# Moving eight projection steps of each SSD group from the group boundary into the scan's slots

### What does this kernel compute?

```python
def token_mix(u, lw, lb, s_init, rows):
    proj = jnp.einsum('btd,de->bte', u, lw['w_in'])
    ...
    cm = jax.nn.silu(centred_dwconv(cm, ...))          # C; x and B likewise
    y_f, h_f = ssd_chunk_scan(xh, dt_f, a[0], bm, cm, s_init[2])
    y_b, h_b = ssd_chunk_scan(_flip(xh), _flip(dt_b), a[1], _flip(bm), _flip(cm), s_init[3])
    y = y_f + _flip(y_b) + xh * lw['ma_d'][:, None]
    ...
    yz = (y * jax.nn.silu(z)).reshape(b, t, MA_GROUPS, MA_INNER // MA_GROUPS)
    yz = rms_norm(yz, ...) * lw['ma_norm_w']
```

### What does the change do?

On TensorE the 8 steps at the start of each group go away, and each of the eight slots gets one step more. On ScalarE the eviction of the last lot (z1) of a group, and the rounding of the weight tile that follows, move from behind the opening of B and C to ahead of it, into the end of the group before, ahead of the sigmoid table's load.

```diff
-        SLOT = (8, 8, 8, 7, 6, 5, 3, 3)
+        SLOT = (9, 9, 9, 8, 7, 6, 4, 4)
...
                 for g in range(G):
-                    fill(8)
                     for half in range(2):
                         turned(g, 2, half)
                     pe.wait_ge(x_ready, 4 * g + 4)
...
                     opened(g, B)
                     opened(g, C)
                     act.preload_act_table_set("natural_log_exp_and_others")
-                    if g > 0:
-                        evict(9 * g + 8)
-                        high(n + X1)
                     copied(g, B)
...
                         high(n + 6 + X0)
                         copied(g + 1, X0)
                         copied(g + 1, X1)
+                        evict(m + 8)
+                        high(n + 6 + X1)
                         act.preload_act_table_set("sigmoid_and_others")
```

### Where does the old version spend its time?

The page is one execution under the profiler, slowest core; times in us unless marked ns, Lnnn a source line. Parts: engine busy times, 40 slices in busy tenths (PEclk is TensorE's granted clock), DMA queues, the critical chain, the costliest instruction groups (busy, mean ns, idle before and its releaser), DMA issues. The chain is left out here.

```text
span 4346.0 us, 50841 instructions
## 1 busy us (share of the span) xinstructions
PE 3853.1 (89%) x19207; PEld 3089.9 (71%) x19207; DVE 2487.1 (57%) x4067; ACT 1520.6 (35%) x2294; POOL 875.0 (20%) x445
## 2 busy tenths in 40 slices
PE   6989989978999588888789979979799999999995
PEld 3778976448888577777645438868688788888884
DVE  2647860137777377777600139999755454545454
ACT  3423421035555255555510033346422232323231
POOL 0210002003333111111111014422144221212120
PEclk8989999989999799999999989989899999999997
DMA  4110003321111111111042223335655342433331
GB/s 177 44 39 30 30 20 112 126 73 44 44 49 30 37 43 40 44 49 44 20 160 92 111 93 111 120 105 181 222 206 193 119 138 104 136 105 135 106 135 44
DMA packets 135462, 403.35 MB, mean 93 GB/s; under 512 B 16368, under 2 KB 55136, under 8 KB 125664
## 3 DMA queue, kind: packets, MB, share of 16 engines
q1 hardware_dynamic: 135264, 400.68, 26.9%
HBM read 348.18 MB, written 52.45 MB: 92 GB/s over the span
## 5 line engine op out<-in xcount | busy, mean ns | idle before, releaser
L2654 POOL TENSOR_TENSOR ex_vl<-ex_v,ex_vh 128x1024 fp32r<-128x1024 f32 x80 | 191.8, 2398 | 685.8 <-ACT ex_vh L2642 685.8
L344 PE MATMUL ps<-hT_high,ma_wl 128*128 128x384 f32 (+1 forms) x576 | 241.8, 420 | 63.5 <-DVE ma_wl L3601 57.5
L2638 ACT ACTIVATE ex_ab<-ps 128x512 f32<-128x512 f32 x80 | 47.8, 598 | 611.4 <-PE ps L346 611.4
L344 PE MATMUL ps<-ex_xh,ex_ul 128*128 128x512 f32 x640 | 250.1, 391 | 9.6 <-DVE ex_ul L2661 9.6
L2680 DVE TENSOR_TENSOR ex_acc<-ex_acc,ps 128x512 f32<-128x512 f32 x160 | 109.7, 688 | 248.0 <-PE ps L346 248.0
L1822 DVE TENSOR_TENSOR mg_sg<-mg_sg,ps 128x512 f32<-128x512 f32 x32 | 22.0, 687 | 400.3 <-PE ps L1771 365.8
L345 PE MATMUL ps<-ex_xl,ex_uh 128*128 128x512 f32 x640 | 249.9, 391 | 0.0
L346 PE MATMUL ps<-ex_xh,ex_uh 128*128 128x512 f32 x640 | 249.7, 390 | 0.0
L344 PE MATMUL ps<-ex_vh,ex_al 128*128 128x512 f32 x640 | 249.0, 389 | 0.0
L345 PE MATMUL ps<-ex_vl,ex_ah 128*128 128x512 f32 x640 | 249.0, 389 | 0.0
L346 PE MATMUL ps<-ex_vh,ex_ah 128*128 128x512 f32 x640 | 249.0, 389 | 0.0
(11 more groups left out here) (539 smaller groups left out, 10425.0 us busy)
## 6 DMA issues: line engine op xcount, KB each, us to landing
ex_u<-in_peer_u SPq DMA_DIRECT2D x80, 512.0 KB, 4.2
ex_v<-in_peer_v SPq DMA_DIRECT2D x80, 512.0 KB, 4.1
gates_by_expert<-sg_gbuf SPq DMA_DIRECT2D x8, 4096.0 KB, 15.1
ma_w<-in_w_in_ma SPq DMA_DIRECT2D x48, 512.0 KB, 3.6
ev_v<-in_peer_v SPq DMA_DIRECT2D x48, 512.0 KB, 3.6
hg_w<-in_w_in_hg SPq DMA_DIRECT2D x40, 512.0 KB, 3.5
ex_g<-gates_by_expert SPq DMA_DIRECT2D x20, 1024.0 KB, 4.8
mg_wg<-in_w_merge SPq DMA_DIRECT2D x16, 1024.0 KB, 5.0
```

The costliest lines, as they stand in the source:

```text
L344: pe.matmul(out, a[1], b[0], start=start, stop=False)
L2638: act.activation(ab[:, j % 2, :], ps[:, j % 2, :], ACT.Gelu).then_inc(h_read, 1)
L2654: pool.tensor_tensor(vl[:, j], v[:, j % 2], vh[:, j].bitcast(F32), ALU.subtract).then_inc(vl_ready, 1)
```

### What were the times without the change?

| | us |
|---|---|
| median of three runs | 4343.57 |
| lowest, highest | 4341.57, 4347.76 |
| the profiled execution, its own time | 4347.76 |
| its span | 4346.0 |
| TensorE busy over the span | 3853.1 (89%) |
| VectorE busy | 2487.1 (57%) |
| ScalarE busy | 1520.6 (35%) |
| GpSimd busy | 875.0 (20%) |
| TensorE busy from 1640 to 1720, within the stage | 71.38 of 80.00 |
| VectorE, ScalarE busy in the same 80 us | 57.11, 43.85 |

### Did it help?

The edit cost 0.56% of the run time.

| | before | after |
|---|---|---|
| median, us | 4345.47 (4 runs) | 4369.06 (4 runs, 4368.73 to 4370.84) |
| ratio to before | | 1.0056, 95% interval 1.004 to 1.0073 |
| profiled span, us | 4346.0 | 4366.3 |

A forecast was written before the change was run, and what follows sets the result against it. TensorE, busy about nine tenths of the SSD stage, was expected to be held by ScalarE's and VectorE's late opening; six groups at 4.8 us give 29, the seventh boundary 3.6: 4375 us, predicted as 4374, range 4352 to 4390.

The forecast's parts named there:

- The table load 3.6 us later, and with it the first states: Group boundary: ScalarE's table load starts about 1712.05, not 1708.45; B, C, masks and states come 3.6 us later, holding TensorE.
- Four steps in the full slots, 2.1 us, less the 1.0 us wait for an eviction: Slots 0 to 3: four returning steps cost 2.1 us; TensorE's only idle time there, 1.0 us for an eviction, vanishes.
- The last evictions of B 1.6 us later, and so the stretch behind slot 5: Slot 5: B's last evictions wait for work behind the slot's products, adding about 1.6 us per group.
- 1.5 us back from the earlier row product, and four steps hidden in the waits for the low halves: Four steps ahead of slot 5 shorten the 7.1 us for low halves; the earlier row product returns some 1.5 us.
- The sum: Per group 3.6 + 2.1 - 1.0 + 1.6 - 1.5 = 4.8 us; six groups 29 us, seventh boundary 3.6 us, first about nothing.
- Moving the steps as a second loss: Boundary: without the 4.2 us filling block TensorE has nothing for the gap; four steps, 2.1 us, land in slots 0 to 3.
- The way to the other side: Boundary and slots: VectorE and TensorE absorb the late opening, moved steps fill the 7.1 us; 1 us gained a group, 4337 us; faster 0.11.

The follow-up runs named there:

- the last two runs: Against the kernel before (4342.30 us), on one chip: moved steps with eviction and rounding between B and C, 4354.45 us (1.0021); the whole change again, 4370.49 us (1.0058).

### Why was the prediction right in the direction and near in the size, and where its terms were off?

The main cause of the 23.6 us is ScalarE's new order. The eviction of a group's last lot and the rounding of the next weight tile stand ahead of the table load and of the opening of B and C. ScalarE waits 2.11 us for that lot and works 1.63 us on it, so the table load starts 3.65 us later; B and C, the masks and the first state follow on VectorE in program order, and TensorE waits for them. With that order alone the kernel took 1.0097 of the time before (4380.99 against 4338.51 us); with the steps moved alone it took 1.0014; the whole change took 1.0056.

The path can be followed in every kernel that was run. The table gives starts in us behind the first transpose of x at the group boundary, means over groups 1 to 6: C's product on VectorE, the copy of the first state on VectorE, and the third state product on TensorE, which waits for it; then the stretch from there to the row product of slot 1 (a row product is the first matmul that TensorE issues for a slot).

```
kernel                                                 C   state   third product   to row product 1
before                                              7.01   16.65           17.12               5.50
the change                                         10.52   20.12           20.59               5.23
steps moved alone                                   6.90   16.51           16.98               5.40
ScalarE's order alone                              10.58   20.29           20.75               7.47
old steps, eviction and rounding between B and C    8.11   17.84           18.31               5.89
moved steps, eviction and rounding between B and C  8.03   17.60           18.07               5.49
```

Whatever the place of TensorE's steps, the first state comes 9.6 to 9.7 us after C's product, and 3.5 us of the delay of 3.65 arrive at the third state product. The last column is the same work each time; it is 4.7 us at full clock and up to 7.5 where the clock falls.

Point by point:

- **The table load 3.6 us later, and with it the first states.** Right in the six groups with steps: 3.65 us, and the third state product 3.5 us later. The row product of slot 1 came 3.2 us later on average, since TensorE ran the end of that stretch partly at half clock in three of the six groups before and in two after; between groups that ran that end at full clock it is 3.5 (21.8 to 25.3). For group 7, which has no steps to fill with, 3.6 us was forecast and 3.66 came (44.27 to 47.93), but that is luck: ScalarE has no rounding to do there, the table load came only 2.69 us later (2.91 to 5.60 behind the first transpose) and the third state product 2.68; another 0.94 us arose behind it, where the granted clock was 0.54 in place of 0.71. With eviction and rounding between B and C, where only their own work delays C, the stage lost 12.6 us with the old steps and 8.9 with the moved ones: the waiting and the work each carry a share.

- **Four steps in the full slots, 2.1 us, less the 1.0 us wait for an eviction.** Near: slots 0 to 3 took 0.85 us more, where 1.1 was forecast. The step's price can be read off its matmuls, 0.17 us apart at 384 columns. The Trainium skill, page "TensorE: Matmul & The Clock Gate", section "Wait — 56ns, not 53.3ns?", states a spacing of N / 2.4 GHz + about 2.5 ns for warm matmuls. By it 384 columns would take an estimated 0.163 us; the trace has 0.173 us for most of them, some 6% more.

- **The last evictions of B 1.6 us later, and so the stretch behind slot 5.** This is the step that failed: the forecast charged the 1.6 us to each group. The delay is there, but it costs nothing. In slot 5 of group 1 the eviction starts 3.29 us behind the row product of slot 5 before and 4.97 after, 1.68 later. Lines of the three engines in after, then in before (timelines):

```profile
1676.57 1.05 PE L3351 MATMUL ps<-incl,ma_loga 128*128 128x128 f32 x8
...
1681.54 0.48 ACT L3447 COPY ma_raw<-ps 128x384 f32<-128x384 f32 x1 [1.59 <-PE ps L346]
...
1686.47 0.42 ACT L3467 ACTIVATE ma_x<-ma_cv 128x256 f32<-128x256 f32 x1 [0.73 <-DVE ma_cv L3613]
...
1693.19 1.22 DVE L3599 TENSOR_TENSOR ma_wl<-ma_w,ma_wh 128x1024 fp32r<-128x1024 f32 x1
```

```profile
1672.26 1.05 PE L3351 MATMUL ps<-incl,ma_loga 128*128 128x128 f32 x8
...
1675.55 0.46 ACT L3448 COPY ma_raw<-ps 128x384 f32<-128x384 f32 x1
...
1682.14 0.42 ACT L3468 ACTIVATE ma_x<-ma_cv 128x256 f32<-128x256 f32 x1 [2.44 <-DVE ma_cv L3615]
...
1688.89 1.22 DVE L3601 TENSOR_TENSOR ma_wl<-ma_w,ma_wh 128x1024 fp32r<-128x1024 f32 x1
```

  A few microseconds on, ScalarE had waited 2.44 us for VectorE's convolution; now it waits 0.73. The second sigmoid of x starts 9.88 us after the row product of slot 5 before (1672.26) and 9.90 after (1676.57), and the low half of z0 begins 16.63 us after it before and 16.62 after (1693.19). The delay of 1.6 us ended in that wait. The forecast counted it in full because it followed ScalarE's own order and did not ask what the next wait of ScalarE was for.

- **1.5 us back from the earlier row product, and four steps hidden in the waits for the low halves.** Near in the number: 1.0 us came back behind the row product of slot 5, with four steps more done there, and TensorE's waits for low halves fell from 7.1 to 1.4 us. But the forecast left the clock out. From that row product to the next group's first transpose the granted clock was 0.85 to 0.90 in each of the six groups before and 1.00 in all six after, so part of the 1.0 us may be the clock; the two were not separated.

- **The sum.** 3.6 + 1.1 + 1.6 - 1.5 = 4.8 us a group was forecast and 3.2 + 0.85 - 1.0 = 3.1 measured; nearly all of the difference is the 1.6 us that VectorE's convolution hid. The forecast had 30 us (4374 against 4343.57; its terms add up to 32, so 4376) where 23.6 were measured. No term of it stood for the clock.

- **Moving the steps as a second loss.** The forecast spoke of it so: a gap with nothing to cover it, and full slots. Alone it cost 1.2 us of the stage, and 0.14% by the times (interval 0.05 to 0.24). With ScalarE's new order it gives back: that order alone lost 36.3 us in the stage, the whole change 22.6. Of the 2.4 us a group between the two (88.70 and 86.34), the stretch up to the row product of slot 1 gives 2.4 (28.22 and 25.82), and 2.2 of it is the clock behind the third state product (7.47 and 5.23 us). With the eight steps at the boundary TensorE waits 3.5 us before that product and runs at half clock behind it in every group. With the steps moved it waits 1.3 to 2.3 us there. Its long wait of 5.7 us lies ahead of B's transposes, and the clock falls for 6.8 us in every group there too (in group 2 from 1716.2 to 1723.0), but this runs out over work that VectorE's chain hides, ahead of the third state product at 1728.55; only groups 1 and 3 have a second fall behind it. Slots 0 to 3 take 0.86 more, and the stretch behind slot 5's row product gives 0.8 back.

- **The way to the other side**, in which the late opening is absorbed since 4.2 us of matmuls no longer stand ahead of B, did not come: what held the group's first states was not the queue of matmuls but the chain through ScalarE's sigmoids and VectorE's masks and states, and this one got longer by all that was put ahead of it.

What stays open: where the clock falls is on record only in profiled executions, and the times of the kernel before ran from 4333.5 to 4353.9 us over chips and executions. Stage and time differ (1.2 against some 6 us for the moved steps alone, 12.6 against some 19 with eviction and rounding between B and C, 36 against some 42 for ScalarE's order alone); whether a different number of falls of the clock in the unprofiled executions makes this difference was not measured. The mean granted clock of each execution points that way: on the chip of the last two runs the shortest execution of the kernel before (4338.48 us) had 0.944 and the longest (4353.90 us) 0.940.

### What carries over to other kernels?

Work put ahead of a table load or an activation that another engine's chain begins with can delay that chain by the work and by what it waits for, as here, where 3.5 of 3.65 us arrived: look in the trace for the wait that the moved instruction brings along (here 2.11 of 3.74 us), not only for its duration. Cover by filling work on one engine says nothing of a chain that runs past it over two others. And follow a delay to the next wait of the engine it falls on; one that ends in a wait for somebody else costs nothing, as 1.6 us did here. A forecast that fits one number may do so by two errors: group 7 met its 3.6 us with 2.7 us of delay and 0.9 us of half clock.

### What did the runs show of the hardware?

In the kernel before, TensorE waited 2.0 us for the first state in each of six groups; in three of them the granted clock fell to 1.2 GHz right behind the wait, in three it stayed at 2.4 GHz. With ScalarE's order alone the wait was 3.5 us and all six groups had the fall, which began before the wait was over. With the old steps and eviction and rounding between B and C it was 3.2 us, and again three groups had the fall and three kept 2.4 GHz. So in these traces the length of the wait just ahead does not settle whether the clock falls. At 1.2 GHz a pair of 128 x 256 matmuls took 1.05 us against 0.59. The fall cost 1.6 us a group behind the 2.0 us wait and 2.8 behind the 3.5 us wait, beside the wait itself, and made a loss forecast at 24 us one of 36 in the stage.

A switch of tables took 1.3 us: the load ran 1.28 us, 0.02 us behind the end of the instruction before it, and the activation behind it began 1.29 us after the load's start at 1714.51 in after. The Trainium skill, page "ScalarE: Activation LUTs", section "What ACT_TABLE_LOAD costs", states 1283 ns for the load, with which the trace agrees, and some 1380 ns of drain beside it. Here the measurement differs: the whole switch took 1.3 us and not 2.66.
